# Two blocks in one kernel: the second layer's key and value stage multiplies the context first, then reads one operand that holds both inputs

## The chip, the cores and the metric

One NeuronCore of a Trainium2 chip runs the whole program as one launch. The metric is the device time of that launch in microseconds; the median of three runs of the kernel before is 2078.82 us (2078.52 to 2085.97). The profiled execution lasts 2067.7 us from its first to its last instruction.

## The reference, cut to what matters

The input is one sequence of 256 tokens of width 2048. It goes through a first block (a mixing layer and a feed-forward layer), then through an attention layer and a pooling layer. All is in fp32. The change lies in the attention layer, where keys and values are made from two inputs with the same weights: the layer's own 256 tokens and 256 tokens of context.

```python
def _attention_layer(x, ctx, ...):
    h = _rmsnorm(x, pre_g) * (1 + scale) + shift
    hc = _rmsnorm(ctx, pre_g) * (1 + scale_c) + shift_c
    proj = h @ w_in
    kA, vA, kB, vB = _split_kv(proj[..., Q_W:Q_W + KV_W])
    kA_c, vA_c, kB_c, vB_c = _split_kv(hc @ w_in[:, Q_W:Q_W + KV_W])
    ...
```

`KV_W` is 1024, so both products have a weight of 2048 x 1024. The context does not depend on the first block; `x` does, through the last sum of the feed-forward layer.

## The kernel before, in words

**Steps and halves.** The program is one stream of 610 weight transfers of 512 KB. Two of them, the halves c = 0 and c = 1, make a step: one tile of 128 output features from 2048 input features. A half is eight blocks of 128 input features, and a block of a half is named by kt (0 to 15) here. Stages follow one another: `down2` (16 steps, the end of the feed-forward layer), `ev_kv` (8 steps: the keys and values of the attention layer), then `ev_q`, `ev_q2` and more.

**fp32 in two parts.** A weight half lands in `raw` (SyncE issues the transfer when VectorE has read the slot's former content). ScalarE writes its rounded part `w_hi` (`hi`, L1091), and VectorE the rest `w_lo` (`lo`, L1460). Both have four slots, two for a step. TensorE may use a half when `lo_ready` says so, and it gives the slot back with `halves_used`. An activation tile likewise has a high and a low part, each 256 columns: `b_act` holds the layer's own input and `a_act` the context. A product needs high weight by high activation, high by low, and low by high.

**Two ways of multiplying.** `half_products` (L573 to L575) issues three matmuls of 256 columns for each kt. `joint_products` issues two: the high weight with high and low activation side by side, 512 columns (L586), then the low weight with 256 columns (L587); its upper 256 columns of PSUM are copied by ScalarE (`low_half`, L1099) and added by VectorE.

**The stage `ev_kv` before.** Each step takes a half, runs `joint_products` on `b_act`, then on `a_act`, and goes to the next half. So a step is 2 x 16 pairs of L586 and L587. ScalarE copies two tiles from PSUM, and VectorE adds two (`kv_read`, L2021). Besides, VectorE adds two transfers of 512 KB each step into a running sum for the modulation (L1475, L1477, from `side`, which GpSimd's queue loads when the former one was added).

**How the stage begins.** The own input has to be normed first. After the last `down2` step ScalarE squares the result, GpSimd adds the squares (L539), TensorE sums over partitions (`norm_sums`, L622), VectorE and ScalarE form 1/rms (L1523, L1143, L1525), and `norm` makes sixteen tiles: VectorE scales (L1533), ScalarE writes the high part (L1151), VectorE the low part (L1543, which raises `norm_lo`). In the first step each kt waits for its `norm_lo`. The context's tiles have been ready since the middle of `down2`. Each engine runs its own program in the written order.

Of the kernel before, what the change touches and what calls it, by code (L numbers as in the profile page):

```python
# [24 lines left out]
F32R = mybir.dt.float32r  # L25
# [4 lines left out]
P = 128  # L30
# [68 lines left out]

JOINT = ("gout", "nkv", "up0", "up1", "up2", "up2b", "ev_kv", "ev_q", "ev_q2", "od_u")  # L100

# [150 lines left out]
def build(nc, x, ctx_in, w_main, w_side, cols_in, cons_in, gla_masks_in, counts_in, gate_w2_in, cmp_w2_in, out):  # L252
    stack = ExitStack()
    with stack:
# [13 lines left out]

        RAW, HI, LO, SIDE, RES, A, B, PR, CO = (0, 16 * K, 32 * K, 48 * K, 64 * K, 80 * K, 112 * K, 144 * K, 189 * K)
        raw = at("raw", RAW, [P, 4, HALF])  # L270
# [293 lines left out]
        def _(pe):  # L564
# [24 lines left out]

            def step(stage, i, k, act, kt=16, free=None, second=None, split=None):  # L590
                s = FIRST[stage] + k
                par = s % 2
                if free is not None:
                    pe.wait_ge(*free)
                for c in range(2):
                    if s == 1 and c == 1:
                        pe.wait_ge(S("x_diag"), 1)
                        pe.wait_ge(S("x_fd"), 3)
                        pe.matmul(ps[:, 2, 0:T], ones, x_diag[:, :, :], start=True, stop=True).then_inc(S("x_rb"), 1)
                    pe.wait_ge(lo_ready, i * 4 + (2 * s + c + 1))  # L600
                    nb = min(8, kt - 8 * c)
                    splits = split or [None, None]
                    if stage in JOINT:
                        mm = joint_products(par, c, par, act, c == 0, c == 1, splits[0])
                        if second is not None:
                            mm = joint_products(2 + par, c, par, second, c == 0, c == 1, splits[1])
                        mm.then_inc(halves_used, 1)
                        continue
                    mm = half_products(ps[:, par, 0:T], c, par, range(nb), *act, 8 * c, c == 0, c == 1, splits[0])
                    if second is not None:  # L610
                        mm = half_products(ps[:, 2 + par, 0:T], c, par, range(nb), *second, 8 * c, c == 0, c == 1,
                                           splits[1])
                    mm.then_inc(halves_used, 1)

            def norm_sums(name):
                if name == "ffn":
                    pe.wait_ge(S("squares_added"), 8)
                    pe.matmul(ps[:, 2, 0:T], ones, f_sum[:, 0, :], start=True, stop=False)
                    pe.matmul(ps[:, 2, 0:T], ones, f_sum[:, 1, :], start=False, stop=True).then_inc(S("sums_ready"), 1)
                    return  # L620
                pe.wait_ge(S("squares_added"), square_at(name) + 16)
                pe.matmul(ps[:, 2, 0:T], ones, sq_sum[:, :], start=True, stop=True).then_inc(S("sums_ready"), 1)  # L622

            def run(stage, act, kt=16, second=None, split=None, summed=None, chain=None, before=None):

                base = dve_reads(stage)

                def body(i, k):

                    if stage[-4:] == "_out" and (not isinstance(i, int) or k >= 2):
                        pe.wait_ge(S("squared"), i * 2 + (square_at(summed) + k - 1))
                    step(stage, i, k, act, kt, None if base + k < 2 else (dve_read, i * 2 + (base + k - 1)), second,
                         split if isinstance(i, int) and k == 0 else None)
# [289 lines left out]
            for c, n in enumerate(CHUNKS):  # L924
                silus = sum(CHUNKS[:c])
                run(f"up{c}", a_act, split=None if c else [("norm_lo", normed("ffn", -1))],
                    before=None if c else "ffn")
                if c == len(CHUNKS) - 1:
                    run("up2b", a_act)
                last = c == len(CHUNKS) - 1  # L930
                run(f"down{c}", (b_hi, b_lo), kt=n, split=[("gate_lo", silus)], summed="ev" if last else None,
                    chain=ctx_chain() if last else None)
# [89 lines left out]
            pe.wait_ge(S("ctx_lo"), 8)  # L1022
            run("ev_kv", b_act, second=a_act, split=[("norm_lo", normed("ev", -1)), None], chain=chain)
            run("ev_q", b_act, chain=chain)
# [58 lines left out]
        def _(act):  # L1083
# [9 lines left out]
            def low_half(stage, i, k, dst):  # L1093

                s = FIRST[stage] + k
                act.wait_ge(halves_used, i * 4 + (2 * s + 2))
                act.wait_ge(dve_read, i * 2 + (dve_reads(stage) + k))
                for n, tile in enumerate(dst(k)):
                    ins = act.activation(tile, ps[:, 2 * n + s % 2, T:2 * T], ACT.Copy)  # L1099
                ins.then_inc(S("low_out"), 1)  # L1100

            def ahead(stage, first=0, extra=None, squared=None, of=None, chain=None, low=None):

# [12 lines left out]
                def body(i, k):  # L1116
                    if FIRST[stage] + k + 1 < STEPS:
                        hi(i, FIRST[stage] + k + 1)
# [198 lines left out]
            for stage in ("last", "conv"):  # L1317
                ahead(stage, chain=chain)
            ahead("gout", chain=chain, low=lambda k: [pr[:, GOUT + k, :]])
            ahead("nkv", chain=chain, low=lambda k: [pr[:, NKC + k, :]])  # L1320
            for stage in ("nq", "outg", "outn"):
# [20 lines left out]
            for c, n in enumerate(CHUNKS):  # L1342
                ahead(f"up{c}", extra=gate_silu_steps(act, f"up{c}", sum(CHUNKS[:c]), root), first=0 if c else 2,
                      low=lambda k: [up_x[:, k % 2, :]])
                if c == len(CHUNKS) - 1:
                    ahead("up2b", extra=gate_silu_steps(act, "up2b", sum(CHUNKS[:c]) + 6, root),
                          low=lambda k: [up_x[:, k % 2, :]])
                if c < len(CHUNKS) - 1:
# [3 lines left out]

            root("ev", rstd[:, :])
            shift_hi("ev", sq, b_hi, lambda f: mods[:, f, 0:1])
# [54 lines left out]
            chain = ev_chain()  # L1410
            ahead("ev_kv", chain=chain, low=lambda k: [pr[:, k, :], pr[:, k + 8, :]])
            ahead("ev_q", chain=chain, low=lambda k: [pr[:, 16 + k, :]])
            ahead("ev_q2", chain=chain, low=lambda k: [pr[:, 24 + k, :]])
            ahead("ev_z", extra=z_silu_steps(act, "ev_z", 0), chain=chain)
# [21 lines left out]
            chain = pool_chain()  # L1436
            ahead("od_u", chain=chain, low=lambda k: [pr[:, k, :]])
            act.activation(warm[:, :], ident[:, 0:2], ACT.Silu)
# [15 lines left out]
        def _(dve):  # L1454
# [33 lines left out]

            def reading(stage, read, first=0, chain=None, after=None):

                def body(i, k):
                    s = FIRST[stage] + k
                    if s + 1 < STEPS:
                        lo(i, s + 1)
# [33 lines left out]
            def norm(name, src, y, gain, shift, hi_t, lo_t):  # L1528

                mean_to_rstd(name, ps[:, 2, 0:T], rstd[:, :], D)  # L1530
                for n in range(18):
# [578 lines left out]
            chain = ev_chain()  # L2110
            reading("ev_kv", kv_read, chain=chain)
            reading("ev_q", sum_read("ev_q", 16), chain=chain)
# [203 lines left out]
```

## Time and profile before

| what | value |
|---|---|
| median of three runs | 2078.82 us |
| span of the profiled execution | 2067.7 us |
| what the median has beyond that span | 11.1 us |
| PE busy | 2012.8 us (97%) |
| DVE busy | 1608.2 us (78%) |
| ACT busy | 934.2 us (45%) |
| chain that ended last: PE / DVE | 84% / 10% |

The busy share of PE is that of pipelined matmuls whose records overlap: a matmul of 256 columns has a record of 284 ns, while the next begins some 0.12 us after it began. What a matmul costs in a dense stretch is read from start to start. Whether an engine waits is read from the idle time behind a row, in square brackets, with the releaser.

### The profile page before, as it was taken

What the parts mean: (1) busy time and instruction counts of PE and PEld (TensorE: products, weight loads), DVE (VectorE), ACT (ScalarE), POOL (GpSimd) and SP (SyncE); (2) the same over time, 40 slices, a digit from 0 to 9 for tenths busy, and PEclk for the clock granted to TensorE, in tenths of its full rate; (3) what the DMA queues carried; (4) which work ended last, traced back from release to release, by engine and by line L of the source; (5) the groups of instructions that cost most, each with busy time, mean ns of one, the idle gap of its engine ahead of it and who ended that gap; (6) DMA issues with size and microseconds to landing.
All of it is one profiled execution on the core that took longest, in us unless ns stands there. A gap on an engine that the chain in (4) does not pass through costs nothing.

```text
span 2067.7 us, 37414 instructions
## 1 busy us (share of the span) xinstructions
PE 2012.8 (97%) x13770; PEld 1846.8 (89%) x13770; DVE 1608.2 (78%) x2164; ACT 934.2 (45%) x1334; POOL 169.9 (8%) x264
## 2 busy tenths in 40 slices
PE   7999999999999999999999998999999997999997
PEld 7998898898889998889988897887789995899996
DVE  6986676658888878888878887678887777687755
ACT  6553446555444334443334554245463344444442
POOL 0000000021000000000101111011100120001011
PEclk9999999999999999999999999999999998999998
DMA  6554453356777887777878865576647772668652
GB/s 235 165 158 136 172 189 116 103 171 211 231 233 231 265 286 239 236 235 251 271 262 297 289 215 174 177 249 213 197 162 233 265 273 98 199 212 277 194 190 92
DMA packets 119573, 434.34 MB, mean 210 GB/s; under 512 B 13217, under 2 KB 13601, under 8 KB 119217
## 3 DMA queue, kind: packets, MB, share of 16 engines
q1 hardware_dynamic: 90672, 328.11, 48.2%
q0 software_dynamic: 28800, 104.87, 15.3%
q8 instruction: 65, 1.06, 0.2%
q14 instruction: 36, 0.29, 0.0%
HBM read 430.83 MB, written 2.10 MB: 209 GB/s over the span
## 4 chain that ended last, share of the span: by engine, by line
PE 84%; DVE 10%; issue 2%; DMA 2%; ACT 1%; POOL 0%; SPq 0%; POOLq 0%; ACTq 0%; DVEq 0%
PE ps L586 25%; PE ps L587 13%; PE ps L573 12%; PE ps L574 12%; PE ps L575 12%; DVE w_lo L1460 3%; PE ps L674 1%; PE ps L997 1%; DMA side<-w_side 1%; PE ps L669 1%; PE ps L1007 1%; PE ps L710 1%; DVE mod_sum L1477 1%; DVE sq L1533 1%; ACT w_hi L1091 0%
## 5 line engine op out<-in xcount | busy, mean ns | idle before, releaser
L1460 DVE TENSOR_TENSOR w_lo<-raw,w_hi 128x1024 fp32r<-128x1024 f32 x610 | 734.8, 1246 | 51.1 <-ACT w_hi L1091 49.1
L1091 ACT ACTIVATE w_hi<-raw 128x1024 fp32r<-128x1024 f32 x610 | 622.0, 1054 | 317.5 <-PE ps L575 305.0
L586 PE MATMUL ps<-a_act,w_hi 128*128 128x512 f32 x2112 | 748.9, 398 | 6.9 <-DVE a_act L1543 4.3
L587 PE MATMUL ps<-a_act,w_lo 128*128 128x256 f32 x2112 | 592.6, 281 | 0.0
L586 PEld LDWEIGHTS ps<-a_act,w_hi 128*128 128x128 f32 x2112 | 397.2, 188 | 105.1 <-issue 6.7
L573 PE MATMUL ps<-b_act,w_hi 128*128 128x256 f32 x1536 | 439.2, 286 | 2.4 <-DVE b_act L1953 1.7
L574 PE MATMUL ps<-b_act,w_hi 128*128 128x256 f32 x1536 | 436.6, 284 | 0.0
L575 PE MATMUL ps<-b_act,w_lo 128*128 128x256 f32 x1536 | 436.5, 284 | 0.0
L587 PEld LDWEIGHTS ps<-a_act,w_lo 128*128 128x128 f32 x2112 | 400.2, 189 | 0.7 <-issue 0.7
L573 PEld LDWEIGHTS ps<-b_act,w_hi 128*128 128x128 f32 x1536 | 296.8, 193 | 3.0 <-DVE b_act L1953 1.9
L574 PEld LDWEIGHTS ps<-b_act,w_hi 128*128 128x128 f32 x1536 | 296.8, 193 | 0.0
L575 PEld LDWEIGHTS ps<-b_act,w_lo 128*128 128x128 f32 x1536 | 296.8, 193 | 0.0
L573 PE MATMUL ps<-a_act,w_hi 128*128 128x256 f32 x912 | 261.1, 286 | 4.0 <-DVE w_lo L1460 4.0
L574 PE MATMUL ps<-a_act,w_hi 128*128 128x256 f32 x912 | 259.2, 284 | 0.0
L575 PE MATMUL ps<-a_act,w_lo 128*128 128x256 f32 x912 | 259.2, 284 | 0.0
L1477 DVE SCALAR_TENSOR_TENSOR mod_sum<-side,csil,mod_sum 128x1024 f32<-128x1024 f32 x180 | 227.9, 1280 | 20.6 <-DMA side<-w_side 17.4
L498 POOL DMA_DIRECT2D side<-w_side x200 | 106.8, 534 | 1434.4 <-DVE mod_sum L1477 804.8
L573 PEld LDWEIGHTS ps<-a_act,w_hi 128*128 128x128 f32 x912 | 176.3, 193 | 5.3 <-DVE w_lo L1460 3.9
L574 PEld LDWEIGHTS ps<-a_act,w_hi 128*128 128x128 f32 x912 | 176.3, 193 | 0.3 <-issue 0.2
L575 PEld LDWEIGHTS ps<-a_act,w_lo 128*128 128x128 f32 x912 | 176.2, 193 | 0.0
L1099 ACT ACTIVATE up_x<-ps 128x256 f32<-128x256 f32 x88 | 33.9, 385 | 273.8 <-PE ps L587 273.8
L586 PE MATMUL ps<-b_act,w_hi 128*128 128x512 f32 x384 | 141.6, 410 | 4.8 <-DVE b_act L1543 4.7
(320 smaller groups left out, 1816.2 us busy)
## 6 DMA issues: line engine op xcount, KB each, us to landing
raw<-w_main SPq DMA_DIRECT2D x610, 512.0 KB, 4.4
side<-w_side POOLq DMA_DIRECT2D x200, 512.0 KB, 4.6
x_tok<-x_in SPq DMA_DIRECT2D x4, 512.0 KB, 7.2
ctx_tok<-ctx_tok SPq DMA_DIRECT2D x1, 2048.0 KB, 11.4
y_out<-o_tok SPq DMA_DIRECT2D x4, 512.0 KB, 3.0
table<-counts_tab SPq DMA_DIRECT2D x1, 512.0 KB, 13.1
cons<-cons_in SPq DMA_DIRECT2D x1, 478.0 KB, 10.6
table<-masks_in SPq DMA_DIRECT2D x1, 448.0 KB, 10.5
```

The source lines that it names most:

```text
L498: pool.dma_start(side[:, n % 2, :], src).then_inc(side_full[n % 2], 16)
L573: pe.matmul(out_ap, wh, act_hi[:, kt, :], start=first and n == 0, stop=False)
L574: pe.matmul(out_ap, wh, act_lo[:, kt, :], start=False, stop=False)
L575: mm = pe.matmul(out_ap, wl, act_hi[:, kt, :], start=False, stop=last and n == len(blocks) - 1)
L586: pe.matmul(ps[:, bank, :], wh, act[:, kt, :, :], start=first and b == 0, stop=False)
L587: mm = pe.matmul(ps[:, bank, 0:T], wl, act[:, kt, 0, :], start=False, stop=last and b == 7)
L669: mm = pe.matmul(ps[:, MOD_BANK.get(stage, 7), vecs * t + c:vecs * t + c + 1], summed[c][:, t * P:(t + 1) * P], ones[:, 0:1], start=True, ...
L674: return pe.transpose(ps[0:ncols, bank, at_col:at_col + rows], src_ap, ident[base:base + rows, base:base + rows])
L1091: act.activation(w_hi[:, slot, :], raw[:, slot, :], ACT.Copy).then_inc(hi_ready, 1)
L1099: ins = act.activation(tile, ps[:, 2 * n + s % 2, T:2 * T], ACT.Copy)
L1460: dve.tensor_tensor(w_lo[:, slot, :], raw[:, slot, :], w_hi[:, slot, :].bitcast(F32), ALU.subtract)\
L1477: ins = dve.scalar_tensor_tensor(out=summed[c], in0=side[:, n % 2, :], scalar=value, in1=summed[c], op0=ALU.mult, op1=ALU.add)
```

## The change

`a_act` and `b_act` become the two halves of one tile `ba_act`, so that one access takes the same kt and part of both inputs: two runs of 256 columns, 32 KB apart. `ev_kv` leaves the list `JOINT`. Its steps 0 and 1 are written out in `context_first`: context products of step 0 and step 1 (four halves), with the sum over partitions after the first of these halves, then the own products of both steps, each with its wait on `norm_lo`. Both kinds are three matmuls of 256 columns for each kt, in two column ranges of one PSUM bank. Steps 2 to 7 (`both_inputs`) use three matmuls of 512 columns for each kt, the columns being own and context. Step 1's weights are split into their parts ahead of the norm rather than behind it. A step's PSUM is read by one copy of 512 columns.

```diff
-        a_act = at("a_act", A, [P, 16, 2, T], F32R)
-        b_act = at("b_act", B, [P, 16, 2, T], F32R)
+        ba_act = at("ba_act", B, [P, 2, 16, 2, T], F32R)
+        b_act, a_act = ba_act[:, 0, :, :, :], ba_act[:, 1, :, :, :]
...
+            def half(stage, k, c, act, cols, kts, first, last, split=None):
...
+                    pe.matmul(ps[:, bank, cols], wh, act[:, kt, 0, :], start=first and b == 0, stop=False)
+                    pe.matmul(ps[:, bank, cols], wh, act[:, kt, 1, :], start=False, stop=False)
+                    mm = pe.matmul(ps[:, bank, cols], wl, act[:, kt, 0, :], start=False, stop=last and b == 7)
...
+            def context_first(chain):
+                s, base = FIRST["ev_kv"], dve_reads("ev_kv")
+                x_cols, ctx_cols = slice(0, T), slice(T, 2 * T)
+                for k in range(2):
+                    pe.wait_ge(dve_read, base + k - 1)
+                    for c in range(2):
+                        pe.wait_ge(lo_ready, 2 * (s + k) + c + 1)
+                        half("ev_kv", k, c, a_act, ctx_cols, range(8), c == 0, c == 1)
+                        if k == 0 and c == 0:
+                            norm_sums("ev")
+                for c in range(2):
+                    for k in range(2):
+                        mm = half("ev_kv", k, c, b_act, x_cols, range(8), c == 0, c == 1, ("norm_lo", normed("ev", -1)))
+                        if (c, k) == (1, 1):
+                            mm.then_inc(halves_used, 2)
+                        elif k == 0:
+                            mm.then_inc(halves_used, 1)
...
+            def both_inputs(k, chain):
...
+                        pe.matmul(ps[:, bank, :], wh, ba_act[:, :, kt, 0, :], start=kt == 0, stop=False)
+                        pe.matmul(ps[:, bank, :], wh, ba_act[:, :, kt, 1, :], start=False, stop=False)
+                        mm = pe.matmul(ps[:, bank, :], wl, ba_act[:, :, kt, 0, :], start=False, stop=kt == 15)
...
+            hi(0, FIRST["ev_kv"] + 1)
             root("ev", rstd[:, :])
...
+            lo(0, FIRST["ev_kv"] + 1)
             norm("ev", res, sq, lambda f: ev_gain[:, f, 0:1], lambda f: mods[:, f, 0:1], b_hi, b_lo)
             def kv_read(i, k, bank):
-                dve.wait_ge(S("low_out"), low_outs("ev_kv", k))
-                for b, t in ((bank, k), (2 + bank, k + 8)):
-                    y = pr[:, t:t + 1, :]
-                    ins = dve.tensor_tensor(y, psum_tile(b), y, ALU.add)
-                ins.then_inc(dve_read, 1)
+                dve.tensor_copy(pr[:, k:k + 9:8, :], ps[:, bank, :].rearrange("p (a t) -> p a t", a=2)).then_inc(dve_read, 1)
```

TensorE's order where `down2` ends and `ev_kv` begins, before (the first row is `down2`'s last matmul, the rows of `b_act` wait for the norm):

```order
L575 MATMUL ps<-b_act,w_lo 128x256
L622 MATMUL ps<-sq_sum,cons 128x256 [waits squares_added]
L586 MATMUL ps<-b_act,w_hi 128x512 [waits lo_ready,norm_lo,dve_read,ctx_lo]
L587 MATMUL ps<-b_act,w_lo 128x256
...
L586 MATMUL ps<-a_act,w_hi 128x512
```

The same place now (both inputs are called `ba_act`; L666 is the sum, L617 to L619 are steps 0 and 1, the rows with `norm_lo` the own products, L653 to L655 step 2):

```order
L575 MATMUL ps<-ba_act,w_lo 128x256
L617 MATMUL ps<-ba_act,w_hi 128x256 [waits lo_ready,dve_read,ctx_lo]
L618 MATMUL ps<-ba_act,w_hi 128x256
L619 MATMUL ps<-ba_act,w_lo 128x256
...
L666 MATMUL ps<-sq_sum,cons 128x256 [waits squares_added]
L617 MATMUL ps<-ba_act,w_hi 128x256 [waits lo_ready]
...
L617 MATMUL ps<-ba_act,w_hi 128x256 [waits norm_lo]
...
L653 MATMUL ps<-ba_act,w_hi 128x512 [waits lo_ready,dve_read]
L654 MATMUL ps<-ba_act,w_hi 128x512
L655 MATMUL ps<-ba_act,w_lo 128x512
```

The sum stood ahead of all products of the stage and stands behind 24 of them; the first product that waits for the norm stands behind 96 that don't.

VectorE's order around the norm, before (L1523 is the first row of the norm, L1543 its last):

```order
L1911 TENSOR_TENSOR res<-ps,res 128x256 [waits halves_used]
L1523 TENSOR_SCALAR rstd<-ps 128x256 [waits sums_ready]
...
L1543 SCALAR_TENSOR_TENSOR b_act<-sq,mods,b_act 128x256 [waits norm_hi] x3
L1460 TENSOR_TENSOR w_lo<-raw,w_hi 128x1024 [waits hi_ready] x2
L1475 TENSOR_SCALAR mod_sum<-side,csil 128x1024 [waits side_full0]
L1477 SCALAR_TENSOR_TENSOR mod_sum<-side,csil,mod_sum 128x1024 [waits mods_added,side_full1]
L2021 TENSOR_TENSOR pr<-ps,pr 128x256 [waits low_out,halves_used]
L2021 TENSOR_TENSOR pr<-ps,pr 128x256
```

And now (L1506 is `lo`, L1569 the first row of the norm, L1589 its last, L2065 the copy of step 0):

```order
L1957 TENSOR_TENSOR res<-ps,res 128x256 [waits halves_used]
L1506 TENSOR_TENSOR w_lo<-raw,w_hi 128x1024 [waits hi_ready] x2
L1569 TENSOR_SCALAR rstd<-ps 128x256 [waits sums_ready]
...
L1589 SCALAR_TENSOR_TENSOR ba_act<-sq,mods,ba_act 128x256 [waits norm_hi] x3
L1521 TENSOR_SCALAR mod_sum<-side,csil 128x1024 [waits side_full0]
L1523 SCALAR_TENSOR_TENSOR mod_sum<-side,csil,mod_sum 128x1024 [waits mods_added,side_full1]
L2065 COPY pr<-ps 128x2x256 [waits halves_used]
L1506 TENSOR_TENSOR w_lo<-raw,w_hi 128x1024 [waits hi_ready] x2
```

Step 1's two `lo` moved from behind the norm to before it, and step 2's stand behind the copy of step 0.

## Rows read from the trace of the kernel before

**Rows 1.** The page's first line: span and instructions.

```profile
span 2067.7 us, 37414 instructions
```

**Rows 2.** Stretches: us; busy PE, PEld, DVE, ACT, POOL; TensorE clock; DMA share, GB/s.

```profile
1252.00:1258.00 6.00, 0.70 (x2) 0.30 (x2) 3.44 (x6) 1.28 (x4) 0.72 (x1) 0.85 0.44 160
1258.00:1264.00 6.00, 5.08 (x14) 3.21 (x14) 6.00 (x16) 4.03 (x10) 0.00 (x0) 0.59 0.00 0
1264.00:1275.00 11.00, 10.83 (x63) 9.39 (x62) 10.56 (x21) 7.09 (x13) 0.57 (x1) 1.00 0.24 59
```

**Rows 3.** PE in order of time, `down2` to `ev_kv`: start, length, instruction, idle before.

```profile
1247.00 0.28 PE L573 MATMUL ps<-b_act,w_hi 128*128 128x256 f32 x1
...
1251.56 0.28 PE L575 MATMUL ps<-b_act,w_lo 128*128 128x256 f32 x1
1253.61 0.70 PE L622 MATMUL ps<-sq_sum,cons 128*128 128x256 f32 x2 [1.76 <-POOL sq_sum L539]
1258.86 0.77 PE L586 MATMUL ps<-b_act,w_hi 128*128 128x512 f32 x1 [4.55 <-DVE b_act L1543]
...
1259.63 0.72 PE L586 MATMUL ps<-b_act,w_hi 128*128 128x512 f32 x1
1260.15 0.41 PE L587 MATMUL ps<-b_act,w_lo 128*128 128x256 f32 x1
...
1264.31 0.49 PE L586 MATMUL ps<-b_act,w_hi 128*128 128x512 f32 x1 [0.17 <-DVE b_act L1543]
```

**Rows 4.** PE in order of time: the beginnings of steps 1 and 2.

```profile
1273.08 0.40 PE L586 MATMUL ps<-b_act,w_hi 128*128 128x512 f32 x1
1273.31 0.28 PE L587 MATMUL ps<-b_act,w_lo 128*128 128x256 f32 x1
...
1284.17 0.40 PE L586 MATMUL ps<-b_act,w_hi 128*128 128x512 f32 x1
```

**Rows 5.** DVE in order of time: last `down2` read, norm, step 0.

```profile
1251.88 0.42 DVE L1911 TENSOR_TENSOR res<-ps,res 128x256 f32<-128x256 f32 x1 [1.02 <-PE ps L575]
1254.34 0.42 DVE L1523 TENSOR_SCALAR rstd<-ps 128x256 f32<-128x256 f32 x1 [2.04 <-PE ps L622]
...
1263.78 0.47 DVE L1543 SCALAR_TENSOR_TENSOR b_act<-sq,mods,b_act 128x256 fp32r<-128x256 f32 x1
...
1268.53 1.27 DVE L1543 SCALAR_TENSOR_TENSOR b_act<-sq,mods,b_act 128x256 fp32r<-128x256 f32 x3
1270.14 2.36 DVE L1460 TENSOR_TENSOR w_lo<-raw,w_hi 128x1024 fp32r<-128x1024 f32 x2 [0.34 <-ACT w_hi L1091]
1272.42 0.75 DVE L1475 TENSOR_SCALAR mod_sum<-side,csil 128x1024 f32<-128x1024 f32 x1
...
1274.47 0.75 DVE L2021 TENSOR_TENSOR pr<-ps,pr 128x256 f32<-128x256 f32 x2
```

**Rows 6.** ACT in order of time: the last square, and step 1's high parts.

```profile
1252.34 0.42 ACT L1114 ACTIVATE sq_tile<-res 128x256 f32<-128x256 f32 x1 [2.64 <-DVE res L1911]
...
1269.06 2.00 ACT L1091 ACTIVATE w_hi<-raw 128x1024 fp32r<-128x1024 f32 x2
```

**Rows 7.** A weight transfer's issue (SP in order of time).

```profile
1248.43 0.33 SPq L457 DMA_DIRECT2D raw<-w_main  x1
```

**Rows 8.** The page's DMA issues: size, median us from issue to landing.

```profile
raw<-w_main SPq DMA_DIRECT2D x610, 512.0 KB, 4.4
```

**Rows 9.** DVE by form: a PSUM copy of 512 columns (count, busy us, mean ns, idle before).

```profile
L1579 DVE COPY res<-ps 128x512 f32<-128x512 f32 x8 | 5.5, 686 | 8.5 <-PE ps L674 8.5
```

**Rows 10.** Chain of waits: start, us, what (four records are two matmuls of 512).

```profile
1295.43 1.72 PE ps L954 x4
...
1384.53 6.06 DMA side<-w_side
...
1410.62 1.72 PE ps L1007 x4
```

**Rows 11.** Who waited for whom, 1242 to 1360 us: total us, times, longest.

```profile
POOL side L498 <- DVE mod_sum L1477: 67.6, 14, 15.3
```

More of the change, by code:

```diff
@@ L588, in joint_products, with step @@
                 return mm
-            def step(stage, i, k, act, kt=16, free=None, second=None, split=None):
+            def step(stage, i, k, act, kt=16, free=None, split=None):
                 s = FIRST[stage] + k
@@ L601, in step @@
                     nb = min(8, kt - 8 * c)
-                    splits = split or [None, None]
+                    waits = split[0] if split else None
                     if stage in JOINT:
[L604 to L612, printed above, removed]
-                    mm.then_inc(halves_used, 1)
+                        mm = joint_products(par, c, par, act, c == 0, c == 1, waits)
+                    else:
+                        mm = half_products(ps[:, par, 0:T], c, par, range(nb), *act, 8 * c, c == 0, c == 1, waits)
@@ new lines, in context_first @@
+            def context_first(chain):
[15 more added lines that the diff above has]
+                            mm.then_inc(halves_used, 1)
+                for k in range(2):
+                    next(chain)
@@ L621, in norm_sums, with run @@
                 pe.wait_ge(S("squares_added"), square_at(name) + 16)
-                pe.matmul(ps[:, 2, 0:T], ones, sq_sum[:, :], start=True, stop=True).then_inc(S("sums_ready"), 1)
-            def run(stage, act, kt=16, second=None, split=None, summed=None, chain=None, before=None):
+                pe.matmul(ps[:, 4 if name == "ev" else 2, 0:T], ones, sq_sum[:, :], start=True, stop=True)\
+                  .then_inc(S("sums_ready"), 1)
+            def run(stage, act, kt=16, split=None, summed=None, chain=None, before=None):
                 base = dve_reads(stage)
@@ L1022, in _ @@
             pe.wait_ge(S("ctx_lo"), 8)
-            run("ev_kv", b_act, second=a_act, split=[("norm_lo", normed("ev", -1)), None], chain=chain)
+            context_first(chain)
+            for k in range(2, COUNT["ev_kv"]):
+                both_inputs(k, chain)
             run("ev_q", b_act, chain=chain)
@@ L1097, in low_half, with ahead @@
                 act.wait_ge(dve_read, i * 2 + (dve_reads(stage) + k))
[L1098 to L1102, printed above, removed]
+                act.activation(dst(k), ps[:, s % 2, T:2 * T], ACT.Copy).then_inc(S("low_out"), 1)
+            def ahead(stage, first=0, extra=None, squared=None, of=None, chain=None, low=None, rounded=1):
                 base = dve_reads(stage)
@@ L1116, in body @@
                 def body(i, k):
-                    if FIRST[stage] + k + 1 < STEPS:
+                    if FIRST[stage] + k + 1 < STEPS and (not isinstance(i, int) or k + 1 >= rounded):
                         hi(i, FIRST[stage] + k + 1)
@@ L1410, in _ @@
             chain = ev_chain()
-            ahead("ev_kv", chain=chain, low=lambda k: [pr[:, k, :], pr[:, k + 8, :]])
-            ahead("ev_q", chain=chain, low=lambda k: [pr[:, 16 + k, :]])
-            ahead("ev_q2", chain=chain, low=lambda k: [pr[:, 24 + k, :]])
+            ahead("ev_kv", chain=chain, rounded=2)
+            ahead("ev_q", chain=chain, low=lambda k: pr[:, 16 + k, :])
+            ahead("ev_q2", chain=chain, low=lambda k: pr[:, 24 + k, :])
             ahead("ev_z", extra=z_silu_steps(act, "ev_z", 0), chain=chain)
@@ L1436, in _ @@
             chain = pool_chain()
-            ahead("od_u", chain=chain, low=lambda k: [pr[:, k, :]])
+            ahead("od_u", chain=chain, low=lambda k: pr[:, k, :])
             act.activation(warm[:, :], ident[:, 0:2], ACT.Silu)
@@ L1487, in read_mods, with reading @@
                                   vbc(col("mod_b", t0, 8), vecs), ALU.add).then_inc(S("mods_read"), 1)
-            def reading(stage, read, first=0, chain=None, after=None):
+            def reading(stage, read, first=0, chain=None, after=None, rounded=1):
                 def body(i, k):
                     s = FIRST[stage] + k
-                    if s + 1 < STEPS:
+                    if s + 1 < STEPS and (not isinstance(i, int) or k + 1 >= rounded):
                         lo(i, s + 1)
```

37 lines of the change are left out of this document (27 added, 10 removed).

## The prediction

> **What bounds the kernel now.** I read the page first: PE is nearly always busy and holds most of the chain, so a gain must come from time in which PE waits or from fewer PE cycles. The span is 2067.7 us [rows 1]; the median of the runs lies 11.1 us above it, and I take these 11.1 us as unchanged and the sum as one on the median. Then the busy time by stretch: around the change PE has its one real gap, 0.70 us of work in 1252 to 1258, and in 1258 to 1264 fourteen matmuls at a granted clock of 0.59, between the levels 1.2 and 2.4 GHz; from 1264 it is 1.00 [rows 2]. The order of time on PE shows why: the last `down2` matmul begins at 1251.56, the sum over partitions stands 1.76 us for GpSimd, the first product of the stage 4.55 us for VectorE's norm, and the eighth, at 1264.31, still waits for it [rows 3]. So in 12.6 us PE does the sum and seven pairs, and then it is dense: step 1 begins at 1273.08, step 2 at 1284.17 [rows 4].
>
> What a matmul costs is read from start to start. In `down2` 38 matmuls of 256 columns lie between 1247.00 and 1251.56 [rows 3], 0.120 us each. In `ev_kv` a step of 32 pairs takes 1284.17 - 1273.08 = 11.09 us [rows 4], 0.3466 us a pair, 0.693 us for one kt of both inputs.
>
> **Steps 0 and 1, on PE.** New work: two steps, 16 kt, two inputs, three matmuls, 192 x 0.120 = 23.0 us (128 matmuls before, 4 x 5.54 = 22.2 us by the pair). It can start 0.12 us after the last `down2` matmul, at 1251.68: the four halves of the context want no norm. The first half lasts to 1254.56. Then comes the sum, 0.70 us in the row at a clock that was falling [rows 3]; its squares were ready at 1253.61, so it waits for nothing, and I take 0.5. Three more context halves end at 1263.7, the four own ones at 1275.2, if nothing is late.
>
> **What can be late.** Step 1's split is now ahead of the norm. ScalarE takes its two high parts (2.00 us) behind the last square, which ends at 1252.75 [rows 6]; the slots are free by then, and the second raw half, issued at 1248.43 [rows 7], lands 4.4 us later [rows 8], at 1252.8, before it is wanted at 1253.7. VectorE's two low parts begin 1.08 us after ScalarE's start and last 2.36 us [rows 5, 6], so the norm starts at 1256.1 rather than 1254.34, 1.8 us later. The sum, done at 1255.1, is not what it waits for. All low parts of the norm move by 1.8: that of kt 7, done at 1264.25 before, to 1266.0; the last, 1269.80, to 1271.6 [rows 5]. PE reaches kt 7 of the own products at 1263.7 + 7 x 0.36 = 1266.2 and kt 15 (after both first halves) at 1263.7 + 5.76 + 2.52 = 1272.0. Both are ready, by 0.2 and 0.4 us. So the norm is hidden by the context, with almost no slack: what it is later still, PE waits.
>
> Step 2 needs its own split. VectorE behind the norm: the two modulation sums, 2.05 us (1272.42 to 1274.47 before [rows 5]), from 1271.6 to 1273.6; the copy of step 0, priced by a PSUM copy of the same 512 columns, 0.69 [rows 9], to 1274.3 (step 0 ends on PE at 1272.3, since the order is half 0 of both steps, then half 1); then `lo`, 1.2, to 1275.5. ScalarE's part for it is done by 1272, its second half by 1273.5. So PE starts step 2 at about 1275.6, where VectorE, not PE, is last by 0.3 us. Before, it was 1284.17: **8.6 us** gained. Behind VectorE's copy wait the next `lo` and sums; step 3's is due only at 1286, and the modulation transfers, issued when a sum ends, may take the 6.06 us of the side transfer in the chain [rows 10] and still leave it ready.
>
> **Steps 2 to 7.** For one kt PE streams 1536 columns as before, in three matmuls rather than four. No row shows 512-column matmuls of this kind in a sequence, so I bound them. From above: start to start of L586 is 0.231 us [rows 4], three are 0.693, and nothing is saved. From below: two fp32 matmuls of 512, two records each of two passes, take 1.72 us [rows 10], 0.215 a pass; three are 0.645, and 96 kt x 0.048 = 4.6 us are saved. In between: the pair less a 256-column one is 0.3466 - 0.120 = 0.2266, three 0.680, 1.3 us saved. The nearest rows are those of the same kind, 0.231 and 0.2266; I take 0.229, so 96 x (0.693 - 0.687) = **0.6 us**.
>
> The TensorE page of the Trainium skill ("TensorE: Matmul & The Clock Gate", "Back-to-back issue gap") gives N / 2.4 + 2.5 ns from one matmul to the next, 216 ns for 512 columns; by it the saving would be 4.4 us. The trace disagrees with it at 256 columns, 120 ns in place of 109, so the sum doesn't use it, and it stands beside the first rival.
>
> The new operand jumps by 32 KB in its middle. The only such operand in the trace, the scores' keys (L1007, two runs of 256, 8 KB apart), costs four records 1.72 us, like L954, whose operand is unbroken [rows 10]; so I price the jump at nothing. 
>
> **Sum.** 8.6 + 0.6 = 9.2 us; 2078.8 - 9.2 = 2069.6 us, 0.44% faster.
>
> **Rivals.**
> 1. *The 512-column matmuls are cheaper* (chance 0.18): at 0.215 the gain is 13.2, 2065.6 us. For it: fp32 passes of that width run so. Against it: 256 alone and the pair both show some 13 ns more for each matmul of this kind.
> 2. *The jump in the operand slows PE* (0.05): the mechanism on the slower side. It hits 288 matmuls; at 9.2 / 288 = 32 ns each the gain is gone, at 68 ns the kernel is over 0.5% slower. Were a matmul as long as the pair's first one at the lower clock, 0.52 us from 1259.63 to 1260.15 [rows 3], it would cost 288 x 0.29 = 84 us: 2153 us. Against it stands L1007.
> 3. *The norm comes later than counted* (0.12): step 1's raw half late (6.06 us as a side transfer rather than 4.4 gives 1254.5, 0.8 us after it is wanted), or VectorE and ScalarE meeting more waits. PE then stands for the norm and for step 2's `lo`, us for us: 1 to 2.5 us given back, 2070.6 to 2072.1.
> 4. *The gain is given back downstream* (0.07): side transfers of 6.06 us stand on the chain in `ev_q` [rows 10]; if they set that stage's pace by themselves, up to all of it goes, 2070 to 2079. Rows 11 speak against it, since each is released by VectorE behind PE.
> The forecast itself has 0.58.
>
> **How the numbers follow.** Half a per cent (10.4 us) is about what a measurement of this kernel can tell from no change, and the forecast lies 1.2 us inside it. Faster by more: rival 1 and one seventh of the forecast's own chance (its spread is about 1 us) plus a little for waits that I overlooked, 0.30. Slower by more: rival 2, and what I can't name, 0.06. The rest, 0.64, is within. The range takes in rival 1 below and rival 3 and half of rival 4 above: 2064.5 to 2073.5; the forecast's own is 2068 to 2071.
>
> **What would show it.** On PE no gap over 0.5 us between `down2`'s last matmul and step 2, at a clock of 1.00; the context rows at 0.12 us from start to start; the first own product about 12 us after the last `down2` one; the norm's first row some 1.8 us later than before behind `w_lo`; step 2 at 24 us after the last `down2` start, and released by `w_lo`. A step of the later six should last 10.3 to 11.1 us, 48 matmuls at 0.215 to 0.231. I am wrong if a matmul of 512 lies above 0.24, if PE stands over 1 us for `b_act`'s low parts, or if from `ev_q` to the end the stretch is longer than before by more than 1 us.

## The result, and the profile after

| | executions | us | against the kernel before |
|---|---|---|---|
| before, first comparison | 6 | median 2078.67 (2071.71 to 2085.97) | |
| changed, first comparison | 6 | median 2061.57 (2056.64 to 2068.88) | ratio 0.9929, interval 0.9905 to 0.9953 |
| before, all comparisons | 95 | mean 2075.3 (2066.4 to 2086.1) | |
| changed, all comparisons | 42 | mean 2064.0 (2054.8 to 2075.1) | 11.3 us less, interval 9.4 to 13.1; ratio 0.9946, interval 0.9937 to 0.9955 |

The kernel became faster, by 17 us in the first six executions and by 11 in all (intervals of the pooled rows by resampling the executions). The forecast was 2069.6 us with a range of 2064.5 to 2073.5. The range did not hold 2061.57, and the mean of the 42 executions lies just below it.

The page's first line after; it answers [rows 1].

```profile
span 2062.7 us, 37308 instructions
```

The stretches that answer [rows 2], moved by 4 us, since the last `down2` matmul begins at 1255.40 here and at 1251.56 before (the same columns).

```profile
1256.00:1262.00 6.00, 6.00 (x51) 5.95 (x50) 4.08 (x5) 2.73 (x4) 0.74 (x1) 1.00 0.73 259
1262.00:1268.00 6.00, 6.00 (x52) 6.00 (x52) 5.96 (x15) 3.53 (x8) 0.00 (x0) 1.00 0.24 80
1268.00:1279.00 11.00, 11.00 (x93) 10.94 (x92) 10.90 (x23) 6.43 (x11) 1.09 (x2) 1.00 0.10 29
```

Where PE had 2 and 14 matmuls in two stretches of 6 us, it now has 51 and 52, and the granted clock, 0.85 and 0.59 there, is 1.00: the gap is gone, and so is the low clock behind it. PE in order of time (start, length, instruction, idle before), from `down2`'s last matmul to the first of `ev_q`; it answers [rows 3, 4].

```profile
1255.40 0.28 PE L575 MATMUL ps<-ba_act,w_lo 128*128 128x256 f32 x1
1255.52 0.28 PE L617 MATMUL ps<-ba_act,w_hi 128*128 128x256 f32 x1
...
1258.28 0.28 PE L619 MATMUL ps<-ba_act,w_lo 128*128 128x256 f32 x1
1258.40 0.60 PE L666 MATMUL ps<-sq_sum,cons 128*128 128x256 f32 x2
1258.65 0.47 PE L617 MATMUL ps<-ba_act,w_hi 128*128 128x256 f32 x1
...
1278.86 0.28 PE L619 MATMUL ps<-ba_act,w_lo 128*128 128x256 f32 x1
1279.25 0.47 PE L653 MATMUL ps<-ba_act,w_hi 128*128 128x512 f32 x1
...
1288.21 0.39 PE L653 MATMUL ps<-ba_act,w_hi 128*128 128x512 f32 x1
...
1290.02 0.39 PE L655 MATMUL ps<-ba_act,w_lo 128*128 128x512 f32 x1
1290.25 1.88 PE L999 MATMUL ps<-e_ksq,cons 128*128 128x512 f32 x4
...
1348.90 0.39 PE L655 MATMUL ps<-ba_act,w_lo 128*128 128x512 f32 x1
1349.12 0.39 PE L586 MATMUL ps<-ba_act,w_hi 128*128 128x512 f32 x1
```

No row has idle time before it. Step 2 starts 23.85 us after the last `down2` start (1279.25 - 1255.40), where it was 32.61 [rows 3, 4]: 8.76 us. From there to `ev_q` it takes 69.87 us. The same place before, PE in order of time (the first row is the stage's last pair, the second the first of `ev_q`):

```profile
1355.36 0.28 PE L587 MATMUL ps<-a_act,w_lo 128*128 128x256 f32 x1
1355.47 0.39 PE L586 MATMUL ps<-b_act,w_hi 128*128 128x512 f32 x1
```

1355.47 - 1284.17 = 71.30 us before, so steps 2 to 7 gave 1.43. VectorE in order of time; it answers [rows 5].

```profile
1255.72 0.42 DVE L1957 TENSOR_TENSOR res<-ps,res 128x256 f32<-128x256 f32 x1 [1.01 <-PE ps L575]
1257.58 2.36 DVE L1506 TENSOR_TENSOR w_lo<-raw,w_hi 128x1024 fp32r<-128x1024 f32 x2 [1.44 <-ACT w_hi L1138]
1259.86 0.42 DVE L1569 TENSOR_SCALAR rstd<-ps 128x256 f32<-128x256 f32 x1
...
1274.05 1.27 DVE L1589 SCALAR_TENSOR_TENSOR ba_act<-sq,mods,ba_act 128x256 fp32r<-128x256 f32 x3
1275.23 0.74 DVE L1521 TENSOR_SCALAR mod_sum<-side,csil 128x1024 f32<-128x1024 f32 x1
1276.08 1.29 DVE L1523 SCALAR_TENSOR_TENSOR mod_sum<-side,csil,mod_sum 128x1024 f32<-128x1024 f32 x1
1277.29 0.68 DVE L2065 COPY pr<-ps 128x512 f32<-128x512 f32 x1
1277.89 2.35 DVE L1506 TENSOR_TENSOR w_lo<-raw,w_hi 128x1024 fp32r<-128x1024 f32 x2
```

ScalarE in order of time; it answers [rows 6].

```profile
1256.18 0.42 ACT L1159 ACTIVATE sq_tile<-res 128x256 f32<-128x256 f32 x1 [2.42 <-DVE res L1957]
1256.51 1.99 ACT L1138 ACTIVATE w_hi<-raw 128x1024 fp32r<-128x1024 f32 x2
```

The order is the forecast's: step 1's low weights, the norm, two sums, the copy, step 2's low weights. The norm's first row starts 4.14 us behind the start of the last `down2` read where it was 2.46 [rows 5].

The context's tiles are ready later than the section on the kernel before says. VectorE in order of time, the last low part of the context:

```profile
1247.73 1.23 DVE L2036 TENSOR_TENSOR ba_act<-ctx_y,ba_act 128x512 fp32r<-128x512 f32 x1
```

It is done at 1248.96, near the end of `down2` and not in its middle, 6.6 us ahead of the first context product. So the context could be taken first, but with these 6.6 us to spare and no more.

What the change did to the stages behind it, as far as `ev_out`, is seen from two rows of VectorE: the first low weights of `ev_kv` and those of `ev_out`. VectorE in order of time, before:

```profile
1248.52 1.21 DVE L1460 TENSOR_TENSOR w_lo<-raw,w_hi 128x1024 fp32r<-128x1024 f32 x1
...
1619.39 2.35 DVE L1460 TENSOR_TENSOR w_lo<-raw,w_hi 128x1024 fp32r<-128x1024 f32 x2
```

The same rows after:

```profile
1252.36 2.35 DVE L1506 TENSOR_TENSOR w_lo<-raw,w_hi 128x1024 fp32r<-128x1024 f32 x2
...
1613.26 2.35 DVE L1506 TENSOR_TENSOR w_lo<-raw,w_hi 128x1024 fp32r<-128x1024 f32 x2
```

From one to the other it is 370.87 us before and 360.90 after: 10.0 us less, and all of it was there at `ev_q` (10.2, below). The profiled execution was 3.8 us later than that of before when the change began, which is no part of it.

### The profile page after: what moved, and what is told of

Read it like the earlier page. It is cut to its first block, busy times and chain, and to the rows that moved or that the text cites. A ratio compares the mean times of both kernels' runs of the same rounds, so it can differ in the third digit from the quotient of the medians.

```text
span 2062.7 us, 37308 instructions
## 1 busy us (share of the span) xinstructions
PE 2016.0 (98%) x13738; PEld 1849.0 (90%) x13738; DVE 1608.0 (78%) x2156; ACT 930.0 (45%) x1318; POOL 169.3 (8%) x264
## 4 chain that ended last, share of the span: by engine, by line
PE 89%; DVE 8%; issue 1%; ACT 1%; DMA 1%; POOL 0%; SPq 0%; POOLq 0%; ACTq 0%; DVEq 0%
PE ps L586 25%; PE ps L587 12%; PE ps L573 12%; PE ps L575 12%; PE ps L574 12%; DVE w_lo L1506 3%; PE ps L719 2%; PE ps L1042 1%; PE ps L1052 1%; PE ps L714 1%; PE ps L653 1%; PE ps L655 1%; PE ps L654 1%; PE ps L755 1%; DVE pr L1667 0%
## 5 line engine op out<-in xcount | busy, mean ns | idle before, releaser
L586 PE MATMUL ps<-ba_act,w_hi 128*128 128x512 f32 x2240 | 802.0, 402 | 5.5 <-DVE ba_act L1589 4.3
L1506 DVE TENSOR_TENSOR w_lo<-raw,w_hi 128x1024 fp32r<-128x1024 f32 x610 | 734.8, 1246 | 51.8 <-ACT w_hi L1138 50.5
L573 PE MATMUL ps<-ba_act,w_hi 128*128 128x256 f32 x2448 | 700.6, 286 | 5.9 <-DVE w_lo L1506 5.4
L574 PE MATMUL ps<-ba_act,w_hi 128*128 128x256 f32 x2448 | 696.0, 284 | 0.0
L575 PE MATMUL ps<-ba_act,w_lo 128*128 128x256 f32 x2448 | 696.0, 284 | 0.0
L587 PE MATMUL ps<-ba_act,w_lo 128*128 128x256 f32 x2240 | 630.2, 281 | 0.0
L586 PEld LDWEIGHTS ps<-ba_act,w_hi 128*128 128x128 f32 x2240 | 422.7, 189 | 113.5 <-issue 7.2
L573 PEld LDWEIGHTS ps<-ba_act,w_hi 128*128 128x128 f32 x2448 | 472.5, 193 | 7.8 <-DVE w_lo L1506 4.6
L574 PEld LDWEIGHTS ps<-ba_act,w_hi 128*128 128x128 f32 x2448 | 472.4, 193 | 0.3 <-issue 0.2
L575 PEld LDWEIGHTS ps<-ba_act,w_lo 128*128 128x128 f32 x2448 | 472.1, 193 | 0.0
L587 PEld LDWEIGHTS ps<-ba_act,w_lo 128*128 128x128 f32 x2240 | 425.2, 190 | 1.5 <-issue 1.4
L1523 DVE SCALAR_TENSOR_TENSOR mod_sum<-side,csil,mod_sum 128x1024 f32<-128x1024 f32 x180 | 227.9, 1280 | 17.0 <-DMA side<-w_side 13.7
L1145 ACT ACTIVATE pr<-ps 128x256 f32<-128x256 f32 x52 | 19.9, 383 | 165.7 <-PE ps L587 165.7
L2052 DVE TENSOR_TENSOR up_x<-ps,up_x 128x256 f32<-128x256 f32 x88 | 37.2, 423 | 57.3 <-ACT up_x L1145 57.1
L1523 DVE SCALAR_TENSOR_TENSOR mod_odd<-side,csil,mod_odd 128x1024 f32<-128x1024 f32 x60 | 74.2, 1278 | 0.9 <-DMA side<-w_side 0.9
L539 POOL TENSOR_TENSOR sq_sum<-sq_sum,sq_tile 128x256 f32<-128x256 f32 x45 | 42.7, 950 | 194.5 <-ACT sq_tile L1159 194.5
L1957 DVE TENSOR_TENSOR res<-ps,res 128x256 f32 (+1 forms) x48 | 20.3, 422 | 33.8 <-PE ps L575 33.7
L1970 DVE TENSOR_TENSOR res<-ps,res 128x512 f32<-128x512 f32 x16 | 11.1, 692 | 41.6 <-PE ps L575 41.6
## 6 DMA issues: line engine op xcount, KB each, us to landing
ctx_tok<-ctx_tok SPq DMA_DIRECT2D x1, 2048.0 KB, 11.1
```

Of the source, the lines that this page charges most:

```text
L539: pool.tensor_tensor(sq_sum[:, :], sq_sum[:, :], sq_tile[:, k % 2, :], ALU.add)\
L573: pe.matmul(out_ap, wh, act_hi[:, kt, :], start=first and n == 0, stop=False)
L574: pe.matmul(out_ap, wh, act_lo[:, kt, :], start=False, stop=False)
L575: mm = pe.matmul(out_ap, wl, act_hi[:, kt, :], start=False, stop=last and n == len(blocks) - 1)
L586: pe.matmul(ps[:, bank, :], wh, act[:, kt, :, :], start=first and b == 0, stop=False)
L587: mm = pe.matmul(ps[:, bank, 0:T], wl, act[:, kt, 0, :], start=False, stop=last and b == 7)
```

## The experiments

Two theories are parted here. Theory A: the change is worth the 10 us between `down2` and `ev_q`, and the rest of the 17 is how single executions scatter. Theory B: something outside that stretch, above all the new places of `a_act` and `b_act`, quickens the program by another 7. Each kernel's own measure, called the stretch, is the time from its last `down2` matmul to `ev_q`'s first product: 103.91 us before, 93.72 after.

**The changed kernel again**, unaltered (first run, then twice more).

> The changed kernel once more. Theory A (the change cuts 8.8 us at the head of the key and value stage, which the profile shows: 32.6 us before and 23.9 after from the last down2 matmul to step 2; the other 8 us of the medians' difference of 17 are spread between executions): ratio to before 0.9957, within 0.994 to 0.998; stages ahead of ev_kv differ between profiles by several us either way, with no tie to the change. Theory B (something in the change quickens the whole program by about 8 us): ratio 0.992, and the stages ahead of ev_kv shorter than before in every profile.

> The changed kernel unchanged, again, for more executions: 0.9950 to 0.9955 if the 10 us seen in the trace are all, 0.993 to 0.994 if 2 to 4 us come from elsewhere, 0.992 if the first 17 us were right. The first w_lo of ev_kv to the first of ev_out: 360.9 us within 0.3, as in the two traces so far.

> As for the changed kernel above: 0.9950 to 0.9955 if the 10 us seen in the trace are all, 0.993 to 0.994 if 2 to 4 us come from elsewhere.

Median 2064.6, 2067.66 and 2062.77 us (12 executions each), ratio 0.9949 (0.993 to 0.9968), 0.9954 (0.993 to 0.9978) and 0.9948 (0.9929 to 0.9967). The stretch took 93.68, 93.72 and 93.74 us. The ratio of the first comparison (0.9929) did not come again. In these comparisons by themselves, the first run and the other two, the mean lies 10.3 and 11.1 us below that of the kernel before.

**The layout alone.** The kernel before with

```diff
-        RAW, HI, LO, SIDE, RES, A, B, PR, CO = (0, 16 * K, ...
+        RAW, HI, LO, SIDE, RES, B, A, PR, CO = (0, 16 * K, ...
-        a_act = at("a_act", A, [P, 16, 2, T], F32R)
-        b_act = at("b_act", B, [P, 16, 2, T], F32R)
+        ba_act = at("ba_act", B, [P, 2, 16, 2, T], F32R)
+        b_act, a_act = ba_act[:, 0, :, :, :], ba_act[:, 1, :, :, :]
```

> The kernel before with only the places of the two activation tiles exchanged and joined (ba_act); no product is moved. Theory A: ratio 1.000, within 0.003. Theory B, in the form that the new places in SBUF quicken the long stages: ratio 0.996 (8 us less).

> The kernel before with the layout of the changed one and nothing else, again, for more executions: the trace puts 10 us of the change between the last down2 matmul and ev_q, and the executions so far differ by some 11 us in the mean. If the layout gives nothing, ratio 0.9995 to 1.0005 within its interval over all executions of it; if it gives a part of the difference outside ev_kv, 0.998 to 0.999 (2 to 4 us).

> As for the layout alone above: ratio 0.9995 to 1.0005 if it gives nothing, 0.998 to 0.999 if it gives 2 to 4 us; the first w_lo of ev_kv to the first of ev_out 371.0 us within 0.3.

Ratio 0.9983 (0.9963 to 1.0002), 0.9989 (0.9968 to 1.0009) and 1.0016 (0.9996 to 1.0037); 103.99, 104.49 and 103.99 us in the stretch. Over its 36 executions the mean is 1.1 us below the kernel before, interval 3.0 below to 0.9 above. The changed kernel is 10.2 us (7.9 to 12.5) below it. So 7 us from the layout are excluded; 1 or 2 us from it are neither shown nor excluded.

B in its other forms is excluded by the long comparison, whose interval ends at 13.1 us where B wants 17, and the traces agree. From the first low weights of `ev_kv` to the last instruction, the four traces of the old order (the kernel before and the layout alone) take 819.2 to 822.1 us and the four of the changed kernel 810.1 to 810.3, 10.3 us less in the mean. Until these low weights, where nothing of the order was changed, they take 1248.5 to 1258.7 and 1247.3 to 1259.7 us: no gain shows there (means 1252.4 and 1253.0), and most of the scatter of an execution lies there.

**The context first alone**: steps 0 and 1 as changed, steps 2 to 7 by pairs as before (`joint_both`, with ScalarE's copies and VectorE's adds).

```diff
-                both_inputs(k, chain)
+                joint_both(k, chain)
```

> Context first in steps 0 and 1 as in the change, steps 2 to 7 by pairs of 512 and 256 columns for each input as before. Theory A: the head is cut by 8.8 us as in the change, and steps 2 to 7 cost what they cost there to 1 us: ratio to before 0.9957. If the operand of 512 columns of both inputs is what gains the rest, it is 0.996 here and lower by 0.4% in the changed kernel.

**The operand of both alone**: all eight steps with it, the sum ahead of them and step 1's split behind the norm.

```diff
-            context_first(chain)
-            for k in range(2, COUNT["ev_kv"]):
+            norm_sums("ev")
+            for k in range(COUNT["ev_kv"]):
```

> All eight steps by the 512-column operand of both inputs, the first waiting for each normed tile; no context first, step 1's split behind the norm as before. Theory A: step 0 goes at VectorE's pace to the last normed tile (1269.8 us in the trace of before) and ends near 1270.6 rather than 1273.1, then step 1 waits for its split to 1271.4: a gain of 1.5 us at the head and 0.6 later, ratio 0.999. If the operand is the gain, ratio 0.996 or less.

Context first: median 2068.77 us, ratio 0.9969 (0.9948 to 0.9989); step 2 at 23.85 us, the stretch 95.45 us, so 8.5 of the 10.2. Operand of both: 2072.16, ratio 0.9975 (0.9955 to 0.9995); the stretch 100.77, 3.1 less (1.6 of it at the start of step 2, which comes 30.99 us behind the last `down2` matmul), and its first product still waits 4.55 us for the norm. The two differ little in time, which can't part them; their stretches do.

**Step 1's split behind the norm again**, the rest as changed: does the context cover the norm without it?

```diff
-            hi(0, FIRST["ev_kv"] + 1)
...
-            lo(0, FIRST["ev_kv"] + 1)
```

> The changed kernel with one thing undone: ScalarE and VectorE make step 1's high and low weights behind the norm, as in the kernel before. If the early split is what lets the context cover the norm: TensorE does the context of step 0 and the sum (to about 6.4 us after the last down2 start), then stands for step 1's low weights, which come behind the norm, about 19.3 us after that start; six halves of 2.88 us follow, so step 2 starts 36.6 to 41 us after the last down2 start (32.6 before, 23.85 in the changed kernel; the upper end if the clock falls as it did in the gap before), and from that point to the first product of ev_q 69.9 us as in the changed kernel. Whole kernel 2.5 to 7 us slower than before: ratio 1.001 to 1.003. Rival, that the products' new form and order alone give the head's gain and the split's place matters little: 24 to 28 us, ratio 0.995 to 0.997.

Median 2082.79 us (10 executions), ratio 1.0039 (1.0017 to 1.006): slower than the kernel before. That is more than the 1.001 to 1.003 expected, which its interval reaches. PE in order of time:

```profile
1253.70 0.28 PE L575 MATMUL ps<-ba_act,w_lo 128*128 128x256 f32 x1
...
1259.88 0.28 PE L619 MATMUL ps<-ba_act,w_lo 128*128 128x256 f32 x1
1274.49 0.55 PE L617 MATMUL ps<-ba_act,w_hi 128*128 128x256 f32 x1 [14.33 <-DVE w_lo L1505]
1274.84 0.41 PE L618 MATMUL ps<-ba_act,w_hi 128*128 128x256 f32 x1
1275.05 0.41 PE L619 MATMUL ps<-ba_act,w_lo 128*128 128x256 f32 x1
...
1293.22 0.40 PE L653 MATMUL ps<-ba_act,w_hi 128*128 128x512 f32 x1
```

Its stretches, with the columns of [rows 2]:

```profile
1260.00:1274.00 14.00, 0.16 (x2) 0.00 (x0) 13.63 (x33) 9.77 (x18) 0.00 (x0) 0.64 0.00 0
1274.00:1280.00 6.00, 5.51 (x34) 5.54 (x35) 3.43 (x4) 0.04 (x1) 1.10 (x2) 0.70 0.57 193
1280.00:1286.00 6.00, 6.00 (x52) 6.00 (x51) 0.00 (x0) 1.06 (x1) 0.00 (x0) 1.00 0.42 156
```

With step 0's context alone to do, PE stands 14.33 us for step 1's low weights, behind the whole norm in VectorE's order, and goes on with 0.21 us from start to start (0.12 at a clock of 1.00): the 0.70 of the second stretch is a mean of 0.50 until 1277.6, the lower of the two levels, and 0.99 behind it. Step 2 starts at 39.52 us, 6.9 later than before, and the stretch takes 109.34, 5.4 more. So the products' new order is worth nothing, and less, unless the two splits move ahead of the norm with it; the rival that it gives the head's gain by itself is out.

**The own products step by step**: both halves of step 0, then both of step 1.

```diff
-                for c in range(2):
-                    for k in range(2):
+                for k in range(2):
+                    for c in range(2):
```

> The changed kernel with the own products in the order step 0, step 1 in place of half 0 of both, then half 1 of both. If the low parts of the norm come one each 0.74 us, the last 19.5 us after the last down2 start, TensorE now reaches kt 15 of step 0 too early and stands for VectorE about 2.2 us: step 2 starts 25.6 to 26.3 us after the last down2 start (23.85 in the changed kernel), and a wait on the low parts of ba_act stands in TensorE's rows. Rival, that the norm has slack and the order of the halves is worth nothing: 23.8 to 24.1 us and no wait.

2069.19 us (one execution). PE in order of time:

```profile
1258.87 0.28 PE L575 MATMUL ps<-ba_act,w_lo 128*128 128x256 f32 x1
...
1274.88 0.39 PE L617 MATMUL ps<-ba_act,w_hi 128*128 128x256 f32 x1 [0.17 <-DVE ba_act L1586]
1275.67 0.39 PE L617 MATMUL ps<-ba_act,w_hi 128*128 128x256 f32 x1 [0.17 <-DVE ba_act L1586]
...
1285.06 0.40 PE L650 MATMUL ps<-ba_act,w_hi 128*128 128x512 f32 x1
```

Here five kt (three matmuls each) come 0.79 us apart, VectorE's pace, rather than 0.36: 5 x 0.43 = 2.15 us. Step 2 starts at 26.19, 2.34 later than in the changed kernel and within what was expected. The norm has next to no slack, and taking half 0 of both steps first is what makes it fit.

**One unbroken operand** in steps 2 to 7: one input's high and low parts side by side. This kernel leaves out the right pairing of inputs and weights; it computes other products, as many and as wide, so only its pace counts.

```diff
-                        pe.matmul(ps[:, bank, :], wh, ba_act[:, :, kt, 0, :], start=kt == 0, stop=False)
+                        pe.matmul(ps[:, bank, :], wh, ba_act[:, 1, kt, :, :], start=kt == 0, stop=False)
...
```

> The changed kernel, but the operand of the 512-column matmuls of steps 2 to 7 is one unbroken run of 512 (one input's high and low parts side by side) in place of two runs of 256 that lie 32 KB apart; so these steps compute other products, as many and as wide. If the jump is free, as taken in the forecast: 0.229 us from start to start in steps 2 and 5 and 0.231 to 0.236 in the others, steps 2 to 7 in 69.9 us, within 0.3. If the jump is what keeps the 512-column matmul above the 0.215 us of an fp32 pass: 0.215 to 0.222, steps 2 to 7 in 65.5 to 67.5 us.

2061.12 us (one execution). PE in order of time:

```profile
1250.08 0.28 PE L575 MATMUL ps<-ba_act,w_lo 128*128 128x256 f32 x1
...
1273.92 0.47 PE L653 MATMUL ps<-ba_act,w_hi 128*128 128x512 f32 x1
...
1343.82 0.39 PE L586 MATMUL ps<-ba_act,w_hi 128*128 128x512 f32 x1
```

69.90 us for steps 2 to 7, with the jump 69.87. The jump costs nothing, and it isn't what keeps the 512-column matmul above 0.215 us.

**VectorE's order behind the norm**: one modulation sum, step 2's first low weights, the copy, step 2's second low weights, the other sum.

```diff
+                    if rounded == 2 and k == 0:
+                        next(chain)
+                        add_mod(stage, i, products(stage, k)[0])
+                        lo(i, s + 2, (0,))
+                        dve.wait_ge(halves_used, i * 4 + (2 * s + 2))
+                        read(i, k, s % 2)
+                        lo(i, s + 2, (1,))
+                        add_mod(stage, i, products(stage, k)[1])
+                        return
```

> The changed kernel with VectorE's order behind the norm rewritten: one modulation sum, step 2's first low weights, the copy of step 0, step 2's second low weights, the other sum (in the changed kernel: both sums, copy, both low weights). TensorE should start step 2 when its own last product is done, 23.4 to 23.6 us after the last down2 start in place of 23.85, and the wait of 0.39 us on w_lo goes; step 3's low weights stay on time (the second side transfer starts 3 us later). From the stage's first split to ev_out 360.5 us (360.9 in the changed kernel). The time itself can't tell 0.3 us: ratio 0.9945 to 0.9955 if the change is worth the 10 us seen locally, 0.992 to 0.993 if it is worth the 17 us between the two first medians.

Median 2063.3 us (8 executions), ratio 0.9941 (0.9919 to 0.9964). PE in order of time:

```profile
1263.46 0.28 PE L575 MATMUL ps<-ba_act,w_lo 128*128 128x256 f32 x1
...
1286.92 0.28 PE L619 MATMUL ps<-ba_act,w_lo 128*128 128x256 f32 x1
1287.05 0.40 PE L653 MATMUL ps<-ba_act,w_hi 128*128 128x512 f32 x1
```

Step 2 follows 0.13 us behind the last own product, 23.59 us after `down2` (0.26 gained), and the stretch takes 93.39, 0.33 less than in the changed kernel. It is the best of the versions by the trace; by the time it can't be told from the changed kernel.

## Why the prediction was right and wrong

**The head (8.6 us forecast, 8.76 measured): right, step by step.** The sum was not waited for and cost 0.43 us by the rows (0.25 until the next product started, 0.18 more until the one behind it; 0.5 taken). The norm moved by 1.68 us (1.8 taken), the first own product came by count of rows 12.1 us after the last `down2` one (12 taken), and PE did not stand for the norm: its last low part is done at 1275.32, and by the same count PE comes to it at 1275.74, 0.4 us later, as forecast. VectorE was last at step 2, as forecast, by 0.27 us: 0.39 from start to start where 0.12 is dense; with VectorE's order rewritten this wait goes. That the context hides the norm only with the early split, and with almost no slack, is shown by the two experiments on the split and on the order.

**Steps 2 to 7 (0.6 us forecast, 1.4 measured): the mechanism right, the size too small, and a part of the 1.4 not the change's.** By the forecast's price of a pair, one kt of both inputs went from 0.693 to 0.693 - 1.43 / 96 = 0.678 us, 0.226 for each 512-column matmul; the rows at 1288.21 and 1290.02, eight matmuls apart, give the same. But in the trace of before only four of the six steps ran at that price, 0.347 us a pair; steps 3 and 4 ran at 0.353 (last section), which makes 0.4 of the 1.43 us. The new matmuls come 0.227 to 0.228 us apart in the mean of each step, so 1.0 us is the sequence's. That is near the estimate between the bounds, the pair less a 256-column matmul (0.2266, 1.3 us). I took 0.229, half way to the start to start of L586 alone, which lies between a 512- and a 256-column matmul and so is no price of a sequence of 512. Rival 1 (0.215, 4.6 us) did not come. The Trainium skill ("TensorE: Matmul & The Clock Gate", "Back-to-back issue gap") gives N / 2.4 + 2.5 ns, 216 ns for 512 columns, for an isolated gap, and says that a stream of weight loads and matmuls lies below that, at some 131 ns. The trace disagrees with both: in such a stream it has 227.

**The jump in the operand** was priced at nothing, and is nothing: 69.87 us with it, 69.90 without. The Trainium skill ("Advanced Engine Details and Errata", "Memory Cachelines") gives its warning against non-contiguous access for PSUM; for SBUF, where this operand lies, it asks for two hits on a line, which runs of 256 fp32 columns have. The trace agrees that there is nothing to pay.

**Rivals 3 and 4** did not come: the norm was not later than counted, and the gain is still there at `ev_out`. After, between 1250 and 1350 us, the side transfers wait for VectorE 14 times, as in [rows 11]:

```profile
POOL side L498 <- DVE mod_sum L1523: 56.9, 14, 14.2
```

The sign I had named against the forecast, a stretch from `ev_q` to the end that is over 1 us longer, did show: 713.6 us against 712.3. It lies in `od_u` (its first low weights to those of `od_z`: 122.0 us, 120.5 before), and the three traces of the layout alone, whose `ev_kv` is the old one, have 121.9 to 123.5. So it isn't the gain given back; the sign was set finer than such stages repeat.

**The step that failed** is the base: "the median of the runs lies 11.1 us above it" (the span), "and I take these 11.1 us as unchanged and the sum as one on the median". In every listed execution only 1.85 to 1.98 us lie around the span. So the profiled execution had taken about 2069.6 us, and the three behind the median took 2078.52 to 2085.97: what lay between was the scatter of executions, 16 us wide and in sight. The trace of before came to `ev_kv` early, at 1248.5 us, where those of the layout alone came at 1249.3 to 1258.7. Over 95 executions the median is 2075.3, 3.5 us lower than the base I subtracted from. From there the forecast's sum gives 2066.1, and the measured 10.2 us give 2065.1, against a median of 2063.7 over 42 executions.

The 8.0 us between the forecast and 2061.57 are these: 3.5 by the base, 1.0 by a gain that was larger than forecast, 1.4 by which the two long medians differ more than the stretch (10.2 lies in the interval of the long mean), and 2.1 because the first six executions of the changed kernel were quick ones. The first six of the kernel before were slow ones likewise, so that the first difference is 17 us where the long one is 11.

The range was made of the rivals' terms and left no room for scatter. A median of six drawn from the 95 lies 8 times in 10 between 2071.2 and 2078.7, 7.5 us, where the forecast's own range was 3 us wide. The chances followed from a sum near half a per cent; the long comparison, 0.54% less (0.45 to 0.63), is near it still, so it doesn't say which side of it is right.

## What to carry to other kernels

Work that doesn't depend on a norm hides it only if everything this work needs is also ahead of the norm in the other engines' orders: here two splits of weights decide between 10 us gained and 5 lost. Predict from the stretch of the trace, which repeats to 0.1 us in the changed kernel's four traces and to 0.6 in the four of the old order, and subtract the gain from the middle of many executions; what lies between a median and one profiled span is scatter, and belongs in the range.

## What the runs showed that was not expected

**The time goes with the granted clock of the execution.** Executions of one kernel spread over 20 us, and each lists its mean clock: before, 2079.3 us at 0.982 (mean of 20) and 2069.7 at 0.988 (9); changed, 2062.0 at 0.988 (8). Which of the two sets the other is not shown. At equal clock the two kernels differ by 5.3 to 10.0 us (0.982 to 0.990), 7.7 at 0.988, less than the 11.3 in all. This comparison takes out a part of the change, though. The mean clock is 0.9846 over 89 executions before and 0.9864 over 36 of the changed kernel, 0.0018 more, and the low clock that went with the gap is by estimate 0.0016 of that: 6 us at 0.85 and 6 at 0.59 [rows 2], spread over the span.

**The pair of 512 and 256 columns has two paces.** The same stage runs at one of them in one execution and at the other in the next. PE's busy time in L586 between 860 and 920 us (in `up1`, untouched by the change), before (stretch, us, busy PE, busy PEld, clock, DMA share, GB/s):

```profile
860.00:920.00 60.00, 60.00 (x174) 32.35 (x173) 1.00 0.73 238
```

And after:

```profile
860.00:920.00 60.00, 60.00 (x170) 31.88 (x171) 1.00 0.72 234
```

174 and 170 pairs in 60 us at a clock of 1.00; from start to start a pair takes 0.347 us in the one and 0.353 in the other, over the whole of these 60 us. The changed kernel had 174 in two of its four traces and 170 or 171 in the two others, the layout alone 174 or 175 in two of its three and 171 in one; so the pace is no effect of either. In `ev_kv` before the pace changed from step to step. What sets it was not found.
